# Hymba layer on one core: two of three output projection parts as rounded high and low products, and the next unit's scores ahead of this unit's fill

**Profiler page.** The page is one execution under the profiler, slowest core; times in us unless marked ns, Lnnn a source line. Parts: engine busy times, 40 slices in busy tenths (PEclk is TensorE's granted clock), DMA queues, the critical chain, the costliest instruction groups (busy, mean ns, idle before and its releaser), DMA issues.

```text
span 647.5 us, 7082 instructions
## 1 busy us (share of the span) xinstructions
PE 559.0 (86%) x2527; PEld 333.4 (51%) x2527; DVE 284.2 (44%) x666; ACT 167.7 (26%) x329; POOL 111.4 (17%) x155
## 2 busy tenths in 40 slices
PE   3499999879999999999988958999999788887773
PEld 2378777658777764445554654444443333333321
DVE  4668643873624435467765643222222222211233
ACT  5243556632635232231322200101010000000010
POOL 2710032232221100010101010231122111110005
PEclk9999999979999999999989958999999998999987
DMA  8863240330300616000003997999999999999974
GB/s 307 298 275 131 99 161 0 131 130 1 127 4 2 259 53 272 1 1 32 1 34 127 398 399 272 389 413 413 412 412 414 413 410 414 409 414 413 402 306 165
DMA packets 44007, 150.77 MB, mean 233 GB/s; under 512 B 7205, under 2 KB 7368, under 8 KB 39870
## 3 DMA queue, kind: packets, MB, share of 16 engines
q1 hardware_dynamic: 38222, 137.70, 54.5%
q0 software_dynamic: 4592, 8.36, 3.4%
q10 hardware_dynamic: 1152, 4.19, 1.6%
HBM read 142.15 MB, written 16.25 MB: 245 GB/s over the span
## 4 chain that ended last, share of the span: by engine, by line
SPq 23%; PE 13%; DMA 6%; issue 4%; DVE 2%; POOL 1%; ACT 1%; POOLq 0%; ACTq 0%; DVEq 0%
SPq L528 18%; SPq L532 5%; PE pa L1229 4%; PE pa L1041 4%; PE po L1256 2%; DMA act_t<-in_w_expert_down 1%; DMA y_scratch<-gates_w,idx 1%; DMA xn_scratch<-act_t 1%; DMA work<-xn_scratch,idx 1%; DMA ring<-y_scratch 1%; POOL x_sb L729 1%; PE pt L1215 1%; PE pt L991 1%; PE ps L1111 1%; PE po L1097 1%
## 5 line engine op out<-in xcount | busy, mean ns | idle before, releaser
L1229 PE MATMUL pa<-upper,work 128*64 128x512 f32 x176 | 80.1, 603 | 15.9 <-DMA ring<-in_w_expert_up 9.4
L1041 PE MATMUL pa<-ring,upper 128*128 128x512 f32 x192 | 87.5, 599 | 0.0
L1229 PE MATMUL pa<-ring,work 128*64 128x512 f32 x256 | 80.1, 601 | 6.0 <-DMA ring<-in_w_expert_up 6.0
L1041 PE MATMUL pa<-ring_r 128*128 128x512 f32 x160 | 63.3, 396 | 0.0
L1675 DVE SCALAR_TENSOR_TENSOR memq<-memq,gw,pa 128x256 f32<-128x256 f32 x16 | 7.7, 480 | 121.6 <-ACT memq L939 121.6
L1229 PEld LDWEIGHTS pa<-upper,work 128*64 128x64 f32 x176 | 23.5, 139 | 69.3 <-issue 54.0
L1041 PE MATMUL pa<-x_sb_r,ring_r 128*128 128x512 f32 x128 | 53.6, 419 | 5.1 <-DVE ring_r L1579 5.1
L1041 PEld LDWEIGHTS pa<-ring,upper 128*128 128x128 f32 x192 | 34.9, 192 | 39.3 <-issue 39.3
L1041 PE MATMUL pa<-x_sb_r,act_t_r 128*128 128x512 f32 x128 | 50.8, 397 | 0.0
L1041 PE MATMUL pa<-ring_r,memq_r 128*128 128x512 f32 x128 | 41.7, 402 | 7.7 <-DVE act_t_r L1573 7.7
L1256 PE MATMUL po<-ring,memq 128*64 128x512 f32 x128 | 43.5, 642 | 2.6 <-DMA ring<-in_w_expert_down 2.6
(11 more groups left out here) (233 smaller groups left out, 958.6 us busy)
## 6 DMA issues: line engine op xcount, KB each, us to landing
ring<-in_w_expert_down SPq DMA_DIRECT2D x16, 1024.0 KB, 18.4
ring<-in_w_expert_gate SPq DMA_DIRECT2D x32, 512.0 KB, 16.4
ring<-in_w_expert_up SPq DMA_DIRECT2D x32, 512.0 KB, 18.0
ring<-in_w_in SPq DMA_DIRECT2D x6, 2048.0 KB, 8.3
upper<-in_w_expert_gate SPq DMA_DIRECT2D x22, 512.0 KB, 14.4
upper<-in_w_expert_up SPq DMA_DIRECT2D x22, 512.0 KB, 16.6
upper<-in_w_expert_down SPq DMA_DIRECT2D x11, 1024.0 KB, 16.4
ring<-in_w_out SPq DMA_DIRECT2D x3, 2048.0 KB, 8.8
```

The costliest lines, as they stand in the source:

```text
L1041: last = pe.matmul(dst[:, :], x, y, start=(i == 0), stop=(i == len(pairs) - 1))
L1229: last = pe.matmul(pa[u][half, :].rearrange("p (w f) -> p w f", w=2), x_t[:, u, k, half], expert_gu(2 * p + s)[:, :, k, :], start=(k == 0) ...
```

**Starting point.**

| | before |
|---|---|
| device time, median of 3 runs | 650.32 us (649.11 to 651.48) |
| the profiled execution's own time | 649.27 us |
| its span | 647.5 us |
| mean granted TensorE clock | 0.966 of full |
| TensorE (PE) busy | 559.0 us, 86% |
| VectorE (DVE) busy | 284.2 us, 44% |
| ScalarE (ACT) busy | 167.7 us, 26% |
| GpSimd (POOL) busy | 111.4 us, 17% |
| moved by DMA | 150.77 MB, mean 233 GB/s |
| SyncE's queue waiting for the last attention unit (PE po L1097) | 108.1 us, once |
| SyncE's queue waiting for expert gate and up matmuls (PE pa L1229) | 24.6 us in 7 waits |

**Reference program.**

```python
def reference(x, mem, ...):
    xn = rms_norm(x, norm1_g[l])
    u = xn @ w_in[l]
    y_lru = rg_lru_group(u[..., 0:512], u[..., 512:1024], ...)
    o = diff_attention(q, k, v, lam)              # 4 heads, 128-query blocks, causal
    y_diff = (rms_norm(o, diff_head_norm_g[l]) * (1.0 - lam_init)).reshape(B, S, GROUP_WIDTH)
    y_mem = memory_attention(mq, mk, mv)          # 4 heads, 256 memory rows
    x = x + jnp.concatenate([y_lru, y_diff, y_mem], axis=-1) @ w_out[l]
    x = x + hier_moe(rms_norm(x, norm2_g[l]), w_router_group[l], b_router_group[l],
                     w_router_expert[l], b_router_expert[l],
                     w_expert_gate[l], w_expert_up[l], w_expert_down[l])
```

**Patch.** For parts 0 and 2 of the output projection (16 of its 24 tiles) weights and inputs are split into high and low parts. ScalarE writes the high parts, GpSimd the low parts (VectorE that of one half of part 0's weights), and TensorE runs twelve rounded matmuls per tile in place of four float32 ones. Part 1 stays float32. The high weights lie in the tails of the ring's slots, where three down matrices were loaded early; so the first expert to be loaded early is now expert 1 in full (gate, up and down), and the down matrices 2 and 3 come with their experts. In the plan, the scores of the next unit come ahead of this unit's first fill tile (before: behind this unit's transposes), the scaling and turning of differential block 0 comes one unit later, and the first two entries of the output fill are paired by halves.

```diff
--- before.py
+++ after.py
@@ -110,30 +110,38 @@
         q_last = fill.pop(2 * TB - 1)[0]
         fill.insert(7, [])
         wo = lambda c, b, h: ('tile', f'wo{c}', (b, h))
-        fill += [two(0, 0), two(0, 1), two(2, 0), two(1, 0) + [('xs', 0)],
+        fill += [[wo(0, 0, 0), wo(0, 1, 0)], [wo(0, 0, 1), wo(0, 1, 1)], two(2, 0), two(1, 0) + [('xs', 0)],
                  [wo(0, 2, 0), ('x2', 0)], [wo(0, 2, 1), wo(2, 1, 0), ('lo', 0), ('route', 0)],
                  [wo(2, 1, 1), wo(1, 1, 0), ('weigh', 0)], [wo(1, 1, 1), wo(0, 3, 0), ('xs', 1)],
                  [wo(0, 3, 1), ('x2', 1)], [wo(2, 2, 0), ('lo', 1), ('route', 1)],
                  [wo(2, 2, 1), wo(1, 2, 0), ('weigh', 1)], [wo(1, 2, 1), ('xs', 2)]]
+        splits = {8: [('split_o', 0, 0)], 9: [('split_y', 'lru', 0)], 10: [('split_y', 'lru', 1)],
+                  11: [('split_y', 'ym', 0), ('split_o', 0, 1)], 12: [('split_o', 2, 0), ('split_o', 2, 1)],
+                  14: [('split_y', 'lru', 2)], 15: [('split_y', 'ym', 1)], 17: [('split_y', 'lru', 3)],
+                  18: [('split_y', 'ym', 2)], 20: [('split_y', 'ym', 3)]}
+        turned = {NF + 1: 0, 2 * NF: 1, 3 * NF: 2}
         units = [('m', u) for u in range(len(mem_units))] + [('d', u) for u in range(len(diff_units))]
         plan += [('ms', 0), ('me', 0)]
         for n, (kind, u) in enumerate(units):
             f = fill[n]
             if kind == 'd':
                 plan.append(('dc', u))
+            if n == 12:
+                plan.append(('lo_o', 0, 1))
+            if n + 1 < len(units):
+                k, v = units[n + 1]
+                plan += [(k + 's', v), (k + 'e', v)]
             if f:
                 last_tile(*f[0][1:])
             plan += f[0:1]
             plan.extend(('turn', *k) for k in pending)
             pending.clear()
-            if kind == 'd' and u % NF == 0 and u > 0:
-                plan.append(('scale', 'yd', u // NF - 1))
-                pending.append(('yd', u // NF - 1))
+            if kind == 'd' and u in turned:
+                plan.append(('scale', 'yd', turned[u]))
+                pending.append(('yd', turned[u]))
             plan.append((kind + 't', u))
-            if n + 1 < len(units):
-                k, v = units[n + 1]
-                plan += [(k + 's', v), (k + 'e', v)]
             plan += f[1:]
+            plan += splits.get(n, [])
             plan.append((kind + 'v', u))
             if f and f[0][1] in per_head:
                 plan.append(('scale', *f[0][1:]))
@@ -192,6 +200,7 @@
     IN = number([k for k in turns if k[0] == 'in'])
     X2 = number([k for k in turns if k[0] == 'x2'])
     WO = number([k for k in tiles if k[0][:2] == 'wo'])
+    YP = number([k[1:] for k in plan if k[0] == 'split_y'])
     nm = len(mem_units)
 
     with ExitStack() as ctx:
@@ -223,7 +232,7 @@
         mv = memq[:, 1024:2048].rearrange("p (t v) -> p t v", t=MB)
         mq_t = memq[:, 2048:4096].rearrange("p (h s) -> p h s", h=NF)
         act_t, act_t_r = twice("act_t", [P, SLOT])
-        upper = sb("upper", [P, 2 * SLOT])
+        upper, upper_r = twice("upper", [P, 2 * SLOT])
         area = upper[:, 0:4 * NF * S].rearrange("p (w n) -> p w n", w=4)
         y_t = upper[:, 4 * NF * S:2 * SLOT].rearrange("p (f s) -> p f s", f=2 * NF)
         lru = area[:, :, :].rearrange("p w (f s) -> p w f s", f=NF)
@@ -233,7 +242,7 @@
         k_t, q_t, v_sb = lru[:, 0], lru[:, 1], lru[:, 2]
         e_sb = area[:, 3, :].rearrange("p (u c n) -> p u c n", u=2, c=2)
 
-        work = sb("work", [P, 8 * GW + 2 * CONV])
+        work, work_r = twice("work", [P, 8 * GW + 2 * CONV])
         sq, sc, p_t = (work[:, 2 * GW * i:2 * GW * (i + 1)].rearrange("p (u n) -> p u n", u=2) for i in range(3))
         xpad = work[:, 6 * GW:8 * GW + 2 * CONV].rearrange("p (u n) -> p u n", u=2)
         xg = work[:, 0:2 * D].rearrange("p (u d) -> p u d", u=2)
@@ -245,7 +254,7 @@
         ones = sb("ones", [P, P])
         tri = sb("tri", [P, P])
         cmask = sb("cmask", [P, P])
-        gates_w = sb("gates_w", [P, 2, NF, P])
+        gates_w, gates_w_r = twice("gates_w", [P, 2, NF, P])
         rows = sb("rows", [P, P])
         cols = sb("cols", [P, P])
         gain_in = sb("gain_in", [P, 3, KT])
@@ -312,6 +321,11 @@
         act_lo = act_t_r[:, :].rearrange("p (k n) -> p k n", k=KT)
         in_hi = x_sb_r[:, :, :].rearrange("p b d -> p (b d)").rearrange("p (k n) -> p k n", k=KT)
         v_hi = memq_r[:, :].rearrange("p (k n) -> p k n", k=KT)
+        y_lo = upper_r[:, 4 * NF * S:2 * SLOT].rearrange("p (f s) -> p f s", f=2 * NF)
+        y_hi = [gates_w_r[:, g, :, :] for g in range(2)] + [
+            work_r[:, (6 + g) * GW:(7 + g) * GW].rearrange("p (f s) -> p f s", f=NF) for g in range(2)]
+        wo_hi = {k: t.rearrange("p (k n) -> p k n", k=NF) for k, t in (
+            ((0, 0), tails[2]), ((0, 1), memq_r[:, 2048:4096]), ((2, 0), tails[0]), ((2, 1), tails[1]))}
         lw = memq_r[:, :].rearrange("p (c u k f) -> p c u k f", c=2, u=2, k=KT)
 
 
@@ -346,6 +360,8 @@
         sq_ready, ss_ready, rstd_ready, sc_ready, feat_ready = (
             sem(n) for n in ("sq_ready", "ss_ready", "rstd_ready", "sc_ready", "feat_ready"))
         copied = sem("copied")
+        y_hi_ready, y_lo_ready = sem("y_hi_ready"), sem("y_lo_ready")
+        wo_hi_ready, wo_lo_ready = ({k: sem(f"wo_{n}{k[0]}_{k[1]}") for k in wo_hi} for n in ("hi", "lo"))
         mem_nb, mem_exp, diff_nb, diff_exp, p_ready, pt_ready, pv_done = (
             sem(n) for n in ("mem_nb", "mem_exp", "diff_nb", "diff_exp", "p_ready", "pt_ready", "pv_done"))
         wo_added, x1_stored, sum2, rstd2, scaled2, x2_ready, logits_ready = (
@@ -443,6 +459,14 @@
             o = (rb - MB) * P
             return [(tok_hi[h][:, :, o:o + P], h * KT // 2, KT // 2) for h in range(2)]
 
+        def wo_part(c, half, r=False):
+            t = ring_r if r else ring
+            return t[:, CH[f'wo{c}'] % RING, 0:KT * 512].rearrange("p (k n) -> p k n", k=NF)[:, :, half * 512:(half + 1) * 512]
+
+        def y_rows(t, kind, b):
+            f = 0 if kind == 'lru' else NF
+            return t[:, f:f + NF, b * P:(b + 1) * P]
+
         def lru_weights(i):
 
             name, f = lru_tiles[i]
@@ -551,19 +575,21 @@
                     for b in tb:
                         sync.dma_start(x_sb[:, b, :], x_v[b]).then_inc(s_x_again[b], 16)
                 sync.dma_start(chunk(name), src).then_inc(chunk_in[c], 16)
-                if c == CH['v'] + RING:
-
-                    for e in (1, 2, 3):
-                        load_down(e)
 
             def first_weights():
 
+                sync.wait_ge(pa_done, chunk_end(CH['wo0']))
+                load_gate_up(1)
+                load_down(1)
                 sync.wait_ge(pv_done, nm + len(diff_units))
                 load_gate_up(0)
                 load_down(0)
-                for e, name in ((1, 'wo0'), (2, 'wo2'), (3, 'wo1')):
-                    sync.wait_ge(pa_done, chunk_end(CH[name]))
-                    load_gate_up(e)
+                sync.wait_ge(pa_done, chunk_end(CH['wo2']))
+                load_gate_up(2)
+                load_down(2)
+                load_down(3)
+                sync.wait_ge(pa_done, chunk_end(CH['wo1']))
+                load_gate_up(3)
                 load_gate_up(4)
                 load_down(4)
                 sync.wait_ge(ps_done, PS[('lo', TB - 1)] + 1)
@@ -656,6 +682,14 @@
                     raw, u = lru_weights(k[1])
                     pool.wait_ge(lw_hi_ready, k[1] + 1)
                     pool.tensor_tensor(lw[:, 1, u, :, :], raw, lw[:, 0, u, :, :], ALU.subtract).then_inc(lw_lo_ready, 1)
+                if k[0] == 'split_o' and k[1:] != (0, 1):
+                    c, half = k[1:]
+                    pool.wait_ge(wo_hi_ready[c, half], 1)
+                    pool.tensor_tensor(wo_part(c, half, True), wo_part(c, half), wo_hi[c, half], ALU.subtract).then_inc(wo_lo_ready[c, half], 1)
+                if k[0] == 'split_y':
+                    i = YP[k[1:]]
+                    pool.wait_ge(y_hi_ready, i + 1)
+                    pool.tensor_tensor(y_rows(y_lo, *k[1:]), y_rows(y_t, *k[1:]), y_hi[i % 4], ALU.subtract).then_inc(y_lo_ready, 1)
                 if k[0] == 'gate' and k[1] == 'gx':
                     f = k[2]
                     pool.wait_ge(sig_ready, PS[('gx', f)] + 1)
@@ -847,6 +881,11 @@
                                      bias=nb[:, i:i + 1], scale=QK_DIM ** -0.5, accum_out=rs[:, i:i + 1]).then_inc(diff_exp, 1)
 
             n_v = xn_dram.rearrange("(t p) d -> t p d", p=P)
+
+            def y_used(i):
+
+                kind, b = list(YP)[i]
+                return max(PA[('wo0' if kind == 'lru' else 'wo2', (b, h))] for h in range(2)) + 1
 
             def row_squares2(b):
 
@@ -880,6 +919,20 @@
                         act_e.wait_ge(pa_done, chunk_end(CH[name] - 1))
                     h = slice(quarter * KT // QUARTERS, (quarter + 1) * KT // QUARTERS)
```

(35 more changed lines are left out.)

**Predicted.** TensorE was taken to bound the kernel before 370 us, then the expert-weight stream, paced by TensorE freeing slots. Tiles -11.5, early scores -2.5 and splitting waits +1.5 gave -12.5 us: 638 us, range 632 to 644.

**After the run.** The edit cost 0.97% of the run time.

The changed kernel takes 656.0 us (median of 8 runs, 654.0 to 659.4) against 650.1 us for the kernel before on the same chip: ratio 1.0097, 95% interval 1.0072 to 1.0123. It is slower by about 6 us.

What follows compares the result with a forecast made beforehand.

Steps and rivals of the forecast that it cites:

- The early scores: In the 100 us with output tiles as fill, scores issued ahead of the fill should win back 2 to 3 us of TensorE idle.
- The rounded tiles: 16 output tiles of parts 0 and 2 at 2.73 us, not 3.45 us, save 0.72 us each: 11.5 us of TensorE.
- TensorE as the limit: Before 370 us TensorE holds the path, busy 47.8 and 46.7 of 50 us in the windows from 250 to 350 us.
- The splitting: Part 2's two halves of weights must be split on GpSimd within about two units: 1 to 2 us of waits allowed.
- GpSimd's weights: GpSimd's three halves of weights in the splitting were to cost about 5 us each.
- The other way that was named: GpSimd's subtractions behind ScalarE's copies hold up each tile by over 1 us, ending at about 655 us; chance of slower 0.05.
- everything up to the first expert matmul moves the whole end: Bringing the router and first expert pair forward should shift the whole end, as TensorE freeing slots paces the expert-weight stream.
- the new order of the loads: After the last unit only one expert loads before the queue waits for part 2: a 2 to 3 us gap, within existing idle time.

**Why the prediction was wrong.**

The forecast was 638 us, 12.5 us below the kernel before; measured were 656 us, 6 us above. It had three terms. In what follows a fill tile is a 512-column tile of a dense projection that TensorE computes between the steps of an attention unit, and the stage of the output tiles is the time from the first output tile to the first expert matmul.

**The early scores, forecast to win 2 to 3 us, cost more than the whole slowdown.** This is the main cause. I had looked at the 100 us in which output tiles are the fill and saw TensorE waiting for the difference of the exponentials, a wait that early scores do shorten. But the loop that orders the work also runs through the twelve units before, whose fill is a single tile of k, q or v. There, the next unit's scores were the only work between a unit's transposes and its value matmuls, and they hid ScalarE's copy of the transposed probabilities (0.60 us of copy; in the unit whose timeline was read, TensorE went from transposes to value matmuls without a gap). Moved ahead of the fill tile, they left TensorE waiting: its waits for that copy ahead of the first output tile rose from 2.6 to 13.0 us (in the eight memory units alone from 1.4 to 9.4 us), idle time between 140 and 240 us from 5.3 to 13.6 us, and the first output tile started 10.0 us later. With the order changed alone, all tiles still in float32, the kernel took 658.0 us (1.0103, 1.0061 to 1.0145). With the old order restored in those twelve units alone, the changed kernel fell from 1.0097 to 0.9982 (649.4 us). The failed step is the one that put the early scores down as a gain of 2 to 3 us: it took the gain from one stage and didn't ask what the same edit does in the other. It could be read in the trace of the kernel before: in a memory unit the scores start 0.47 us behind the start of the transposes and the copy runs beneath them.

**The rounded tiles, forecast to win 11.5 us, saved the time in TensorE's busy column, and on the path about half of it, which the splitting took back.** The price was right in kind: in the stage of the output tiles, these tiles kept TensorE busy 87.4 us in the kernel with the order changed alone and 77.8 us in the changed one, 9.6 us less. The Trainium skill ("FP8 and Floating Point Precision", "TensorE Precision Notes") has true float32 as four passes through the array. By that a tile of four such products is sixteen passes, an estimate of 0.216 us a pass at 3.45 us per tile. The trace agrees if a rounded matmul is one pass: one follows the last every 0.228 us. On the path the saving was given back: with the same order in both, float32 tiles need 147.6 us for the whole stage and rounded ones 147.4 us; with the scores ahead only from the thirteenth unit on, it is 149.5 and 149.4 us. TensorE's total busy time falls by only 5.4 us of those 9.6 (132.0 to 126.7 us), at a mean granted clock of 0.91 in place of 0.93, and its idle time grows by 5.1 us (15.6 to 20.7 us). Over the whole kernel, with the scores ahead only from the thirteenth unit on, rounded tiles stand at 0.9982 and float32 tiles at 1.0010, intervals overlapping. With the splitting taken out in the same order, the stage took 143.4 us: that is 6.1 us less than with float32 tiles, so about half of the 11.5 us reach the path, and the splitting takes them back (6.1 us in this stage, about 5 us over the kernel). With the old order everywhere the rounded tiles even lose (655.3 us, 1.0051): TensorE waits 12.6 us for the difference of the exponentials instead of 3.3 us. A tile of 2.73 us hides less of the softmax chain on VectorE and ScalarE than one of 3.45 us, but no run has the old order without the splitting, and the trace shows the splitting at work in these waits: the longest, 3.9 us, stands behind a 1.90 us copy of the splitting on ScalarE, and ahead of three others the multiply in that chain was stretched (to 3.13, 0.98 and 1.42 us, from 0.35, 0.42 and 0.49 us) while GpSimd subtracted. I had counted TensorE as the limit because it was about 95% busy. It was that busy because the fill was nearly long enough to cover the chains of the other engines; once the fill shrinks, they come to the surface.

**The splitting, forecast to cost 1 to 2 us, costs about 5 us.** With the scores ahead only from the thirteenth unit on, ScalarE's, VectorE's and GpSimd's part taken out and the same twelve rounded matmuls per tile left in (on other data, so that two of three parts add nothing), the kernel took 644.4 us (0.9908) against 0.9982 with it, and the stage of the output tiles 143.4 us against 149.4 us. I had priced GpSimd's weights well (about 5 us each forecast, 4.6 us measured) and looked for the wait at the tile that reads them. No wait of TensorE for a subtraction on GpSimd is in the trace of the changed kernel. The cost came sideways: without the splitting, TensorE's waits for the difference of the exponentials fell from 3.7 to 1.4 us and those of the differential units' value matmuls for ScalarE's copy from 3.6 to 2.0 us. Two things on the other engines can lead there, and their shares weren't separated. VectorE's multiply ahead of the difference is stretched while GpSimd subtracts: in the changed kernel one of these waits (1.10 us) follows such a multiply of 1.01 us in place of 0.42 us. And the pieces stood ahead of others in the engines' order: VectorE's subtraction of 2.28 us stood ahead of a score maximum, and four copies of 1.9 us stood in ScalarE's queue among exponentials and copies of probabilities. One instance, in the kernel after, VectorE in the thirteenth unit, the first with output tiles as fill:

```profile
253.56 2.28 DVE L1650 TENSOR_TENSOR ring_r<-ring,memq_r 128x2048 fp32r<-128x2048 f32 x1
255.76 0.29 DVE L1508 TENSOR_TENSOR ps<-ps,cmask 128x128 f32<-128x128 f32 x1
```

and what ScalarE and TensorE did for it:

```profile
256.74 0.47 ACT L880 ACTIVATE upper<-ps,nb 128x256 f32<-128x256 f32 x1 [5.04 <-DVE nb L1510]
258.58 0.68 PE L1157 MATMUL po<-upper,work 128*128 128x128 f32 x4 [1.65 <-ACT work L823]
```

The mask of a score (L1508) waits for the subtraction, the exponential (L880) for the mask, the copy of this unit's probabilities stands behind that exponential in ScalarE's order, and TensorE waits 1.65 us.

**The other way that was named.** The prediction had one way to a slower kernel: rounded inputs that come late through ScalarE and GpSimd hold up each tile by over 1 us, ending at about 655 us. The measured 656 us lies beside that number by luck only. Nothing of the kind is in the trace, and with no rounded tile and no splitting at all the early scores alone gave 658.0 us.

**What held.** That everything up to the first expert matmul moves the whole end: from there to the end it is 255.4 us before and 255.7 us after, and 254.1 to 257.3 us in the six other variants. No cost of the new order of the loads shows in these two numbers; no run tests it by itself. That early scores shorten the wait for the difference of the exponentials where output tiles are the fill: with the order changed alone, that stage fell from 152.2 to 147.6 us, more than the 2 to 3 us forecast.

Adding up the time ahead of the first expert matmul in the two traces: 10.0 us lost before the first output tile, 4.8 us won behind it, against 5.25 us measured (392.14 to 397.39 us). Nearly all of the 10.0 us arise behind the first unit's value matmuls: these start at 146.75 us before and 146.94 us after, with the same work done by then. The lower clock of the first 50 us in this trace (0.86 against 1.00) has no part in them, as with the order changed alone the clock there is 1.00 and they start at 146.83 us. The 10.4 us of further waits for ScalarE's copy are of that size. What holds back the rest of the 11.5 us when the splitting is gone (6.1 us of it reached the stage) stays open: TensorE's idle time there is 17.2 us with rounded tiles and 14.7 us with float32 tiles in the same order, at a mean granted clock of 0.90 and 0.92.

**What to carry to other kernels.**

Filler on a busy engine has two ends: moving a piece of work to cover one wait uncovers another, so for each piece ask what runs on the other engines beneath it now, and in every stage that the same loop emits. An engine at 95% busy with interleaved filler isn't thereby the limit: a shorter tile of filler is worth only what the chain that it hides leaves free. And work handed to engines with idle time is priced by where it stands in their order, ahead of which exponential or maximum, not by their busy share.

**What was unexpected of the hardware.**

While GpSimd subtracted the low weights, one form of VectorE instruction stood still. In the kernel after, a multiply by a column on 128x128 took 2.99 us; its form has a mean of 0.29 us in the kernel before. GpSimd, then VectorE:

```profile
228.15 4.60 POOL L688 TENSOR_TENSOR ring_r<-ring,ring_r 128x2048 fp32r<-128x2048 f32 x1 [6.80 <-ACT ring_r L926]
229.84 2.99 DVE L1518 TENSOR_SCALAR upper<-upper,rr 128x128 f32<-128x128 f32 x1
232.87 0.35 DVE L1519 SCALAR_TENSOR_TENSOR upper<-upper,rr 128x128 f32<-128x128 f32 x1
```

The multiply ends at 232.83 us and the subtraction at 232.75 us. It happened again at 267.04 us (2.59 us for 128x256, 0.35 us otherwise; it ended at 269.63 us, where two subtractions kept GpSimd busy from 260.31 to 269.48 us); reductions and operations that read PSUM ran at their usual length meanwhile. Two more multiplies that met GpSimd's shorter subtractions (1.26 and 1.31 us) took 1.00 and 1.01 us. The Trainium skill ("SBUF — State Buffer", "SBUF: two separate sides") tells of a port pair that VectorE and GpSimd share as an exclusive lock for a whole instruction; the trace agrees, as the multiply ended within 0.15 us of GpSimd's subtraction in both of the long cases. Over the kernel, this form costs 12.4 us in place of 6.2 us (four of each of four widths, by their means), and the kernel without the splitting has the short durations again.
